# An encoder layer on one core: GpSimd's order of work, and one square root's place on ScalarE, where the output projection hands over to the feed-forward

### Which function is being tuned?

```python
mix = jnp.concatenate([_rms_norm(o_a, grp_norm_a), _rms_norm(o_m, grp_norm_b)], axis=-1) @ w_out
x = _layer_norm(alpha * x + g1 * mix, ln1_g, ln1_b)

u2 = _layer_norm(x) * (1 + sc2) + sh2
f = (jax.nn.silu(u2 @ w_gate) * (u2 @ w_up)) @ w_down
return _layer_norm(alpha * x + g2 * f, ln2_g, ln2_b)
```

### What was edited?

GpSimd's low parts of the first feed-forward weights, `w_low` of products 1 and 2, move ahead of the fourth pair's sums, and those sums wait for `xh_ready` 9, which VectorE counts at the end of the second scaling of the ninth tile (tile 8). The weight sums `w_sums` stay behind the fourth pair's. On ScalarE, the first square root of the last tile (tile 9, in turn NT + 1) moves from behind `modulate(8)` to ahead of it.

```diff
         for q in range(NP - 1):
             pool.wait_ge(uf_ready, 2 * q + 2)
+            if q == NP - 2:
+                k.w_low(pool, 1, 0)
+                k.w_low(pool, 2, 0)
+                pool.wait_ge(xh_ready, NT - 1)
             if q >= 1:
                 pool.wait_ge(k.sums_out, 16 * q)
             pool.tensor_tensor(s1, a21, a22, ALU.add).then_inc(k.sums_made, 1)
...
             pool.dma_start(k.sum_rows[:, :, q, :], made[:, :, :]).then_inc(k.sums_out, 16)
-        k.w_low(pool, 1, 0)
         k.w_sums(pool, 0)
-        k.w_low(pool, 2, 0)
...
+            if n == NT + 1:
+                root(n - 2, 0)
             if 0 <= n - 3 < NT:
                 modulate(n - 3)
             if n < NT:
                 mix_hi(n)
-            if 0 <= n - 2 < NT:
+            if 0 <= n - 2 < NT - 1:
                 root(n - 2, 0)
```

### What does the profiler show before the change?

One profiled execution on the slowest core, in us unless ns is written; L12 is line 12 of the kernel. 1 busy time (PEld: TensorE's weight loads), 2 busy tenths in 40 slices (PEclk: granted clock), 3 DMA queues, 4 the chain that ended last, 5 costly groups with the idle time before them and its releaser, 6 DMA issues.

```text
span 1757.8 us, 24129 instructions
## 1 busy us (share of the span) xinstructions
PE 1631.2 (93%) x8925; PEld 1394.1 (79%) x8925; DVE 1171.4 (67%) x1579; ACT 844.7 (48%) x1443; POOL 537.1 (31%) x541
## 2 busy tenths in 40 slices
PE   4899965899999999998986999999999999999998
PEld 2898863566666777777766999999999999788886
DVE  3888885687877787648886455445544555655698
ACT  3566643576766766775535333333333334444430
POOL 1133333210212222001242555555555654031000
PEclk8999987899999999999997999999999999999999
DMA  9234448563554545144343443454444446955752
GB/s 363 76 106 122 118 135 211 149 201 116 164 122 113 126 119 122 38 138 154 108 155 121 156 133 123 128 156 156 137 125 137 156 151 225 334 175 175 234 181 102
DMA packets 174949, 266.37 MB, mean 152 GB/s; under 512 B 20568, under 2 KB 117592, under 8 KB 171248
## 3 DMA queue, kind: packets, MB, share of 16 engines
q1 hardware_dynamic: 152476, 172.31, 30.7%
q0 software_dynamic: 20016, 75.71, 14.9%
q10 hardware_dynamic: 2340, 16.80, 3.0%
HBM read 177.82 MB, written 86.87 MB: 151 GB/s over the span
## 4 chain that ended last, share of the span: by engine, by line
PE 67%; issue 10%; DVE 9%; ACT 5%; POOL 4%; DMA 3%; SPq 2%; ACTq 0%; POOLq 0%; DVEq 0%
PE pair L212 18%; PE pair L213 18%; PE pair L214 18%; PE pair L1213 3%; PE pair L1159 2%; PE pair L1160 2%; PE pair L1161 2%; DVE max_col L1353 2%; PE pair L1156 1%; PE pair L1157 1%; POOL qm_tr L723 1%; ACT p_f L1289 1%; DMA w_ada_first<-in_w_ada 1%; PE pair L1240 1%; PE pair L1613 1%
## 5 line engine op out<-in xcount | busy, mean ns | idle before, releaser
L212 PE MATMUL pair<-x_s_hi,gate_up_hi 128*128 128x384 f32 (+1 forms) x704 | 217.8, 309 | 4.5 <-issue 4.5
L214 PE MATMUL pair<-x_s_hi,gate_up_lo 128*128 128x384 f32 (+1 forms) x704 | 217.7, 309 | 0.0
L213 PE MATMUL pair<-x_s_lo,gate_up_hi 128*128 128x384 f32 (+1 forms) x704 | 217.6, 309 | 0.0
L1289 ACT ACTIVATE p_f<-pair 128x1024 f32<-128x1024 f32 (+1 forms) x144 | 140.7, 977 | 138.4 <-PE pair L1157 67.4
L1345 DVE TENSOR_TENSOR p_lo<-p_f,p_hi 128x1024 fp32r<-128x1024 f32 (+1 forms) x144 | 167.2, 1162 | 42.8 <-ACT p_hi L1293 42.4
L1353 DVE TENSOR_REDUCE max_col<-pair 128x1 f32<-128x1024 f32 x128 | 155.7, 1221 | 53.7 <-PE pair L1213 53.7
L1877 DVE TENSOR_TENSOR gate_up_lo<-gate_up_raw,gate_up_hi 128x512 fp32r<-128x512 f32 x86 | 99.9, 1165 | 82.5 <-ACT gate_up_hi L1869 82.3
L212 PE MATMUL pair<-down_hi,hidden_hi 128*128 128x512 f32 x385 | 150.0, 390 | 2.2 <-ACT sum_f L2501 1.7
L214 PE MATMUL pair<-down_hi,hidden_lo 128*128 128x512 f32 x385 | 149.8, 389 | 0.0
L213 PE MATMUL pair<-down_lo,hidden_hi 128*128 128x512 f32 x385 | 149.8, 389 | 0.0
L1293 ACT ACTIVATE p_hi<-p_f 128x1024 fp32r<-128x1024 f32 (+1 forms) x144 | 145.8, 1013 | 4.6
(11 more groups left out here) (309 smaller groups left out, 4130.9 us busy)
## 6 DMA issues: line engine op xcount, KB each, us to landing
w_ada_late<-in_w_ada ACTq DMA_DIRECT2D x16, 1024.0 KB, 5.1
hidden_f<-hidden_sums_rows SPq DMA_DIRECT2D x44, 320.0 KB, 3.1
hidden_rows<-hidden_a SPq DMA_DIRECT2D x39, 320.0 KB, 2.5
gate_up_raw<-in_w_gate SPq DMA_DIRECT2D x44, 256.0 KB, 3.6
gate_up_raw<-in_w_up SPq DMA_DIRECT2D x44, 256.0 KB, 4.1
down_blocks<-in_w_down SPq DMA_DIRECT2D x44, 256.0 KB, 4.4
down_sums_rows<-down_blocks POOLq DMA_DIRECT2D x22, 512.0 KB, 3.9
down_f<-down_sums_rows SPq DMA_DIRECT2D x44, 256.0 KB, 3.4
```

Source lines behind the costliest of these rows:

```text
L212: pe.matmul(out, a[0], b[0], start=start, stop=False, skip_group_check=onto)
L213: pe.matmul(out, a[0], b[1], start=False, stop=False, skip_group_check=onto)
L214: return pe.matmul(out, a[1], b[0], start=False, stop=stop, skip_group_check=onto)
L1289: act.activation(pf[:, c % PS, 0:w], src, ACT.Exp, scale=scale).then_inc(e_done, 1)
```

### How fast was the old version?

| | |
|---|---|
| time, median of 3 runs | 1755.82 us (1753.86 to 1757.39) |
| the profiled execution's own time | 1759.77 us |
| its span in the profile | 1757.8 us |
| TensorE's mean granted clock | 0.965 |
| busy share: TensorE, VectorE, ScalarE, GpSimd | 93%, 67%, 48%, 31% |
| granted clock, 902 to 914 us and 914 to 932 us | 1.00 and 0.67 |
| TensorE busy, 914 to 932 us | 8.25 of 18.00 us |
| fourth pair's four sums on GpSimd (L1493 to L1498) | 905.74 to 913.22 us |
| its store and the load of s2 issued | 913.72 and 918.97 us |

### What was predicted before the run?

TensorE was taken to bound the kernel, waiting in this stretch for tile 9. One branch gave -2 us, the other 0 to +2, and the later one counts: nearly nothing, so 1756.0 us, range 1752.0 to 1759.8.

### Did it help?

New time over old: 1.0015, so close to no change.

The changed kernel takes 1758.18 us (median of 22 runs) against 1756.03 us for the kernel before (22 runs), a ratio of 1.0015 with a 95% interval of 1.0009 to 1.0021. It is slower by 0.15%: the medians differ by 2.15 us, and the ratio makes it some 2.6 us.

A forecast was written before the change was run, and what follows sets the result against it.

The forecast's parts named there:

- the likeliest case: Whole kernel: nearly no change, 1756.0 us, with a chance of 0.64 for a time within 0.2% of before.
- Tile 9's normalised rows 2 us earlier: VectorE's chain for tile 9, freed of a slowed scaling and the root's wait: rows near 930 us instead of 932.
- 3.5 forecast: Start of tile 9's residual: about 3.5 us earlier, released by mix product 9 rather than VectorE, with GpSimd quiet.
- 3 to 4 forecast: Tile 9's scalings on VectorE: GpSimd's sums now run beside them and give back some 3 to 4 us.
- That does not reach the end by itself: ScalarE's last modulation stands behind splitting s2 and s1, whose later sums end at 921 to 923 us instead of 913.2.
- 0 to 2 us had been forecast: Branch through sums, store, load and ScalarE's splits: 0 to +2 us, splits ending at 935 to 937 us.
- both loads were given 4.9 us: Loads from DRAM ahead of ScalarE's splits: 4.9 us after a 5.2 us store, plus issue; s2 lands at 932 to 934.
- a little either way: TensorE's clock: gives a little in either direction on top of the two branches; no size in us stated.

### Why was the prediction right?

The kernel became slower by 0.15%, some 2.6 us, where 1756.0 us and most likely no difference above 0.2% had been forecast: the time lies in the range and within 0.2%, though the likeliest case was put about 2 us too low. The main cause of the outcome is that GpSimd made the fourth pair's sums late: with only those sums put back ahead of the second weights' low part and the wait for tile 8's second scaling, and the rest of the change kept, the ratio to the kernel before fell from 1.0015 to 0.9984, some 5.4 us. In the profiles the first product with tile 9's own rows (product 4) then starts 5.0 us sooner: 3.8 us because ScalarE's last modulation does, and 1.2 us because TensorE runs the product ahead of it at a granted clock of 1.00 instead of 0.50.

- "Tile 9's normalised rows 2 us earlier" was right. Counted from the modulation of tile 7, the last transposes of TensorE start at 27.2 us instead of 29.5. Tile 9's residual started 3.2 us earlier (3.5 forecast), though what came last ahead of it was still VectorE's scaling of tile 8 (to 909.19 us) and not the last mix product (to 908.52 us). Tile 8's second scaling fell from 3.08 to 0.81 us and the wait for the root from 3.29 to 0.43 us, and GpSimd's sums beside VectorE gave part of it back: two passes over tile 9 took 2.16 and 2.49 us where they had taken 1.23 and 1.22, and five operations lost 3.8 us in all (3 to 4 forecast).
- "That does not reach the end by itself", because ScalarE splits s2 and s1 ahead of the last modulation, was right and decided the sign. The sums ended at 18.4 us behind that modulation of tile 7 (forecast, in the same count, 18 to 20; before 10.5), ScalarE idled 3.04 and 2.08 us for the two loads, and the last modulation came 1.67 us later than before; 0 to 2 us had been forecast.
- One term inside it was mis-sized: both loads were given 4.9 us. The second took 8.1 us from its issue, because it shares the DMA engines with the first and with the store of tile 9's rows; with that store held back it took 6.8 us. The first landed at 28.5 us behind the modulation of tile 7, where 29.3 to 31.3 had been reckoned, and hid the error: that the last modulation still came within 0 to 2 us is in part luck.
- The term that was too small is TensorE's clock, put at "a little either way". The earlier tile 9 let TensorE finish its ready work 2.0 us sooner, the late sums put off the product that the chain waits for by 1.6 us, and TensorE stood idle for 5.35 us (before: 1.77) in front of it; that product (the second half of product 6) then ran at a granted clock of 0.50 (1.2 GHz) and took 2.7 us instead of 1.5 at 1.00 (2.4 GHz). Product 4, which follows, starts 2.84 us late, 1.2 us more than the last modulation. With TensorE's earlier work held back, and the sums as late as in the whole change, the clock there was 1.00 and product 4 started 1.3 us sooner. The ratio was 1.0002, but its interval (0.9993 to 1.0011) overlaps that of the whole change, so that the clock's share is shown by the rows and not by the times.
- The two halves of the change are not to be added. The root's move alone gave 0.9984 and GpSimd's order alone 1.0003, while together they gave 1.0015. The root's move shortens the branch through tile 9, and with late sums that is no longer the branch that ends last; what it then does, by the profiles, is to widen the hole in front of TensorE's product.

Behind product 4 the two profiled executions differ in when the clock came back (granted clock 0.98 after and 0.92 before in 958 to 1000 us), and by a later store of GpSimd's weight sums (`down_sums_rows`), at 1019.24 us after and 1022.75 before, counted from the modulation of tile 7, the lag is 1.6 us; at the end of the spans it is 2.0 us. Whether that goes with the change or differs from run to run is not settled; the medians of 22 runs differ by 2.15 us.

### What carries over to other kernels?

Work that ends in a round trip through DRAM is due early, whatever engine makes it: ahead of moving it, count the store, the load, and whatever else will be in the DMA engines then, up to the instruction that stands behind the landing in its engine's program. Where two branches meet, a gain on one is worth only the other's slack, and it can cost if it leaves TensorE idle right in front of the product that the chain needs. Try the halves of such a change one by one: here one half was a gain of 0.16% that the other half hid.

### What did the runs show of the hardware that had not been expected?

The landing of the second of two 1 MB loads went by all that was under way: 6.8 to 6.9 us in the three runs where tile 9's rows were not being stored beside it, and 7.5 to 8.1 us in the five where that store of 0.5 MB was; the first load took 4.6 to 4.9 us. The store paid more: 10.0 to 10.3 us in the three runs that issued it right behind the loads, 5.2 and 6.3 us where it was issued 3.4 to 3.9 us after the first of them, and 2.6 us by itself. The Trainium skill, DMA: Bandwidth & Descriptors, section "Anatomy of one DMA — SWDGE (gpsimd) path", gives some 2.0 us fixed and 436 GB/s for one transfer that GpSimd issues. An estimate from it with all the bytes under way is 6.8 us for the two loads and 8.0 us with the store. These runs, whose loads SyncE issues, agree for the two loads alone; with the store the second load landed near 8.0 us, but the store itself only 9.1 to 11.2 us after the first load's issue, so that the second estimate does not hold for all the bytes.

Which of VectorE's operations GpSimd slows could be read off by operand in part only. With GpSimd busy beside it, the addition of two SBUF operands took up to 2.49 us for 1.23 and the scaling of one up to 3.09 us for 0.81, while the multiplication with an operand in PSUM took 1.22 us either way and the moments of one SBUF operand (`BATCH_NORM_STATS2`) 1.42 us. The Trainium skill, GPSIMD Engine Reference, section "Specifications", says that the two engines share interfaces to SBUF and contend where VectorE has two SBUF inputs or runs in a mode that takes two ports; the rows with two inputs agree, and which mode the scaling ran in no row here tells.
